# Index keys gathered already turned, and index scores as four 64x64 products

## The chip, the core and the metric

The kernel runs on one core of one Trainium2 chip. The metric is the device time of one execution in microseconds; the times given are medians of runs. TensorE is called PE in the rows, with PEld for its weight loads; VectorE is DVE, ScalarE ACT, GpSimd POOL, and SP is the engine that issues most of the plain DMAs.

## What is computed

One inference step of a two-layer decoder trunk. Each layer has three parallel groups of heads (an mLSTM, sparse attention that an indexer selects for, and an RWKV-7 mixer), one output projection and a feed-forward part. The layers run for a prompt of 1024 tokens and for 8 sample sequences of 8 new tokens each, whose past of 8192 keys lies in a paged cache (64 pages of 128 keys for each sequence). The change touches the index scores of the sample sequences alone:

```python
def index_scores(iq, iw, ik, mask):
    s = jnp.einsum('bthd,bsd->bths', iq.astype(jnp.float32), ik.astype(jnp.float32))
    s = jax.nn.relu(s * IDX_DIM ** -0.5)
    score = jnp.einsum('bths,bth->bts', s, iw.astype(jnp.float32) * IDX_HEADS ** -0.5)
    return jnp.where(mask[None], score, -jnp.inf)

def sample_dsa(q, k, v, iq, ik, iw, ck, cv, cik, page_table):
    ...
    ik_all = jnp.concatenate([cik[page_table].reshape(DB, past, IDX_DIM).astype(ik.dtype), ik], axis=1)
    ...
    sc = index_scores(iq, iw, ik_all, key_pos[None, :] <= q_pos[:, None])
    vals, idx = lax.top_k(sc, n_sel)
```

There are 8 index heads of width 64, 8 sequences and 8 new tokens of each, so 64 rows (head, token) of queries for each sequence, and 8192 old keys of width 64. All is in float32. The 256 best keys of each query are used later by the sparse attention.

## The kernel before

The program is a loop over the two layers; in it stand stages one after another, with a barrier of all engines between them. The first stage, `stage_front`, holds everything that the change touches. Its main work is the combined input projection: 72 **units**, each a block of 512 (or 80) output columns for one tile of 128 tokens, that is 8 matmuls over the 1024 inputs (line 405; for the tile of samples, line 403 puts two blocks of 256 columns side by side on the two column halves of the array). All units stand in one fixed order, and every engine walks the same list with its own `step(u)`: TensorE multiplies, ScalarE copies the result out (`evict`), VectorE rotates heads, TensorE turns some of them (`turn_out`), SP stores. The engines meet through semaphores only.

The index scores of the samples are dealt out among the units as **pieces** J. Before, a piece is one sequence with 1024 of its old keys (512 from the first half of the past and 512 from the second), so 64 pieces, then 8 small ones for the new keys; 4 pieces stand in each unit from unit 10 (`START`) on. For a piece:

- GpSimd gathers the keys with two indirect DMAs (line 383), one row of the table for each of 128 partitions. A row is 4 keys of 64 numbers (1 KB), so a gather moves 128 KB. Six buffers `ik` take turns; a gather into a used one waits for the turning that read it (`kt_p`).
- TensorE turns the keys with four transposes of 128x128 (line 440) into PSUM (`pt`), and VectorE and ScalarE copy them to `ikT` (lines 662, 663, 554, 555), so that the 64 index dimensions lie on partitions, the two halves of the past one above the other.
- TensorE multiplies them with a block-diagonal query tile (`iq_diag`, line 449: one matmul of 128 rows, 128 columns and 512 moving columns), ScalarE takes the relu (line 544).
- After every second piece TensorE sums over the heads with the weights in `pick` (line 464: 32 columns of the array each, four products beside one another), and after 8 pieces VectorE places the sums in the score row `s` (line 669).

A float32 matmul shows in the trace as two records. A transposition shows as one.

After the last piece VectorE searches the 256th best score with 32 counts over `s` (line 681), one in each of the following units, and TensorE adds up each count's two halves (line 492). After the search, in the last units and behind them, ranks and a page table are written. The gathers of keys and values in the later attention stage are those of line 2517.

Of the kernel before, what the change touches and what calls it, by code (L numbers as in the profile page):

```python
# [7 lines left out]
F32 = mybir.dt.float32  # L8
# [8 lines left out]
P = 128  # L17
# [106 lines left out]
SUB = 4  # L124
RUN = 4
# [23 lines left out]
def stage_front(nc, l, io, sc, const):  # L149
# [29 lines left out]

    def seq_of(J):  # L180

        return J % 2 * (DB // 2) + J % DB // 2
# [4 lines left out]
    with Stage(nc) as st:  # L187
# [17 lines left out]
        pages = st.sb("pages", [P, 2 * DB], I32)  # L205
        pf = st.sb("pages_f", [P, 2 * DB])
        lq = st.sb("layer_run", [P, 1])
        idx = st.sb("idx", [P, PIECES, 2 * DB], U32)
        ring = [st.sb(f"ik{n}", [P, 2, RUN, HD]) for n in range(RING)]
        qa = st.sb("iq_all", [P, 2, 4, NS])  # L210
        iq = st.sb("iq_diag", [P, DB, 2, IH, DT])
        ikn = st.sb("ik_new", [HD, NS])
        iwc = st.sb("iw_cols", [P, 2, DB])
        pk = st.sb("pick", [P, DB * (P + DT)])
        kt = [st.sb(f"ikT{b}", [P, 4, P]) for b in range(2)]
# [18 lines left out]
        pi = [st.ps(f"pi{i}", [P, 512]) for i in range(2)]  # L234
# [10 lines left out]
        (pages_l, idx_r, zeroed, i_loaded, iq_r, kt_p, kt_r, i_p, i_r, w_p, placed) = (st.sem(n) for n in (  # L245
            "pages_loaded", "idx_ready", "zeroed", "index_loaded", "iq_ready", "kT_psum", "kT_ready", "idx_psum", "relu_ready", "sum_psum", "score_placed"))
# [4 lines left out]
        with nc.Block() as block:  # L251
            @block.sync
            def _(sp):
# [77 lines left out]
                sp.dma_start(pages[:, :], io["pages"]).then_inc(pages_l, 16)  # L331
# [39 lines left out]
            @block.gpsimd  # L371
            def _(pool):
                pool.memset(iq[:, :, :, :, :], 0.0).then_inc(zeroed, 1)
                pool.memset(pk[:, :], 0.0).then_inc(zeroed, 1)
                pool.memset(pr[1][:, :], 0.0).then_inc(zeroed, 1)
                pool.wait_ge(idx_r, 1)
                for J in range(TURNED):
                    m, b = J // DB, seq_of(J)
                    if J >= RING:

                        pool.wait_ge(kt_p, J - RING + 1)
                    for f in range(2):
                        pool.indirect_dma_start(ring[J % RING][:, f, :, :].rearrange("p o d -> p (o d)"), None, table,  # L383
                                                bass.IndirectOffsetOnAxis(ap=idx[:, m, 2 * b + f:2 * b + f + 1], axis=0)).then_inc(got[J % RING], 16)

            @block.tensor
            def _(pe):
# [46 lines left out]
                def turn(J):  # L434
                    pe.wait_ge(got[J % RING], 32 * (J // RING + 1))
                    if J:
                        pe.wait_ge(kt_r, 2 * J)
                    for f in range(2):
                        for a in range(RUN // 2):
                            ins = pe.transpose(pt[f][:, a, :], ring[J % RING][:, f, 2 * a:2 * a + 2, :].rearrange("p e d -> p (e d)"), ident[:, :])  # L440
                    ins.then_inc(kt_p, 1)

                def score(J):
                    b = seq_of(J)
                    if J >= 2:
                        pe.wait_ge(i_r, J - 1)
                    if J < TURNED:
                        pe.wait_ge(kt_r, 2 * J + 2)
                        ins = pe.matmul(pi[J % 2][:, :], iq[:, b, :, :, :].rearrange("p a h t -> p (a h t)"), kt[J % 2][:, :, :], start=True, stop=True)
                    else:  # L450
                        ins = pe.matmul(pi[J % 2][0:HD, 0:NS], iq[0:HD, b, 0, :, :].rearrange("p h t -> p (h t)"), ikn[:, :], start=True, stop=True)
                    ins.then_inc(i_p, 1)

                def weigh(J):
                    m = J // DB
                    pe.wait_ge(i_r, J + 2)
                    if J % DB == 0 and m:
                        pe.wait_ge(placed, m)
                    if m < PIECES:
                        for f in range(2):  # L460
                            for k in range(2):
                                b = seq_of(J + k)
                                r = f * NS + b // (DB // 2) * 32
                                ins = pe.matmul(acc[r:r + 32, :], pk[:, b * P + r:b * P + r + 32], rl[(J + k) % 4][:, :], start=(J % DB == 0), stop=(J % DB == DB - 2))
                    else:
                        for k in range(2):
                            b = seq_of(J + k)
                            ins = pe.matmul(acc[:, 0:NS], pk[0:HD, b * P:(b + 1) * P], rl[(J + k) % 4][0:HD, 0:NS], start=(J % DB + k == 0), stop=(J % DB + k == DB - 1))
                    ins.then_inc(w_p, 2)
# [3144 lines left out]
```

## Time and profile before

| what | value |
|---|---|
| device time, median of 3 runs | 6515.59 us (6501.82 to 6523.53) |
| profiled execution, span | 6596.6 us |
| granted TensorE clock, mean over the span | 0.842 |
| PE busy (share of the span) | 5426.8 us (82%) |
| DVE busy | 2900.2 us (44%) |
| ACT busy | 1507.0 us (23%) |
| POOL busy | 494.9 us (8%) |

The span runs from the first to the last instruction of one profiled execution. Busy shares are means over stages of very different kinds. The granted clock is 1.0 for the 2.4 GHz level and 0.5 for the 1.2 GHz level. In a timeline row the numbers are the start, how long the merged instructions took, and at the end in brackets the idle time of the engine ahead of them with what ended it. The start of one row to the start of the next is what a row costs its engine when nothing is idle.

### The profile page before, as it was taken

How to read it: one execution, taken by the hardware profiler on the slowest of the kernel's cores; microseconds unless marked ns; L12 is line 12 of the kernel's file. 1: busy time of each engine (PE TensorE's matmuls, PEld its weight loads, DVE VectorE, ACT ScalarE, POOL GpSimd, SP SyncE). 2: the span in 40 equal slices, each digit the busy share in tenths (PEclk: the TensorE clock that was granted, in tenths of full speed). 3: DMA queues.
4: the chain of work that ended last, by engine and by line, in shares of the span. 5: the costliest groups of instructions: out<-in, count | busy, mean ns of one | idle time of the engine just before them, and what ended most of it. 6: DMA issues, size and time to landing. Idle time of an engine off the chain costs nothing. (4 is left out here: it accounts for less than half of the span.)

```text
span 6596.6 us, 62854 instructions
## 1 busy us (share of the span) xinstructions
PE 5426.8 (82%) x22562; PEld 3271.5 (50%) x22562; DVE 2900.2 (44%) x6756; ACT 1507.0 (23%) x3002; POOL 494.9 (8%) x522
## 2 busy tenths in 40 slices
PE   6999575475788899999989976745658989999997
PEld 4444353254566466654344434433545764666543
DVE  3366554377644233330043755544775432333201
ACT  3400222155333111100033002312553321111000
POOL 3400231000000000000033003300000000000000
PEclk9999566575879999999989996655658889999998
DMA  4231431200000331122132323311100023111122
GB/s 159 92 119 66 115 102 55 67 27 15 13 18 15 127 112 58 49 69 61 49 129 98 111 77 107 116 46 47 34 8 20 13 82 122 58 58 49 60 68 99
DMA packets 355053, 460.12 MB, mean 70 GB/s; under 512 B 72882, under 2 KB 258164, under 8 KB 354324
## 3 DMA queue, kind: packets, MB, share of 16 engines
q1 hardware_dynamic: 322020, 356.04, 16.6%
q0 software_dynamic: 32768, 100.70, 5.0%
q8 instruction: 148, 2.42, 0.2%
q14 instruction: 117, 0.96, 0.0%
HBM read 346.53 MB, written 120.25 MB: 71 GB/s over the span
## 5 line engine op out<-in xcount | busy, mean ns | idle before, releaser
L405 PE MATMUL pp<-w_in,nT 128*128 128x512 f32 x1792 | 815.6, 601 | 0.0
L3283 PE MATMUL pg<-nT,wgu 128*128 128x364 f32 (+1 forms) x2112 | 671.2, 471 | 15.7 <-DMA wgu<-in_w_up 15.7
L3283 PE MATMUL pu<-nT,wgu 128*128 128x364 f32 (+1 forms) x2112 | 665.1, 468 | 0.0
L3353 PE MATMUL pm<-w_down,hT 128*128 128x512 f32 x1408 | 610.5, 597 | 24.3 <-DMA hT<-scratch_hT 24.3
L3283 PEld LDWEIGHTS pg<-nT,wgu 128*128 128x128 f32 x2112 | 404.1, 191 | 260.9 <-issue 21.3
L3283 PEld LDWEIGHTS pu<-nT,wgu 128*128 128x128 f32 x2112 | 401.3, 190 | 242.3
L405 PEld LDWEIGHTS pp<-w_in,nT 128*128 128x128 f32 x1792 | 326.8, 191 | 388.5 <-issue 388.2
L3353 PEld LDWEIGHTS pm<-w_down,hT 128*128 128x128 f32 x1408 | 269.5, 192 | 364.8 <-issue 364.8
L3305 DVE TENSOR_SCALAR sig<-exp_neg 128x364 f32<-128x364 f32 x132 | 46.1, 349 | 681.2 <-ACT exp_neg L3294 681.2
L2517 POOL DMA_INDIRECT kv_sel<-in_cache_kv,kv_idx x256 | 247.2, 965 | 1217.8 <-DVE kv_idx L2660 995.9
L3306 DVE RECIPROCAL exp_neg<-sig 128x364 f32<-128x364 f32 x132 | 319.4, 2420 | 4.5
L3381 DVE TENSOR_TENSOR x_tile<-pm,x_tile 128x512 f32<-128x512 f32 x32 | 22.1, 692 | 612.9 <-PE pm L3353 612.9
L681 DVE TENSOR_SCALAR_CACHE_REDUCE area<-s,cand 128x4160 f32<-128x4160 f32 x62 | 281.9, 4546 | 2.2
L3294 ACT ACTIVATE exp_neg<-pg 128x364 f32<-128x364 f32 x132 | 62.3, 472 | 953.1 <-PE pg L3283 952.8
L383 POOL DMA_INDIRECT ik<-in_cache_idx_k,idx x256 | 242.9, 949 | 301.9 <-PE pt L440 249.8
L3145 PE MATMUL pm<-w_out,yT 128*128 128x512 f32 x512 | 226.5, 601 | 0.0
L2185 ACT ACTIVATE area<-score,cand 128x768 f32<-128x768 f32 (+2 forms) x192 | 198.0, 1032 | 117.5 <-DVE cand L2334 114.4
L537 ACT ACTIVATE proj<-pp 128x512 f32<-128x512 f32 (+1 forms) x130 | 71.1, 547 | 632.7 <-PE pp L405 572.6
L2528 PE MATMUL bank<-page_ranks,page_of_slot 64*128 64x130 f32 x512 | 137.7, 413 | 90.2 <-DVE slot_page L2652 61.2
L2124 PE MATMUL bank<-kT,qT 64*128 64x512 f32 (+3 forms) x384 | 179.6, 581 | 24.2 <-DVE mx L2304 24.1
L1808 PE MATMUL bank<-c_ident,lora_in 128*128 128x128 f32 x32 | 10.6, 433 | 212.8 <-ACT lora_in L1741 212.8
L2651 DVE TENSOR_SCALAR_CACHE_REDUCE seen<-bank,c_slots 128x128 f32<-128x128 f32 x256 | 89.5, 350 | 214.4 <-PE bank L2528 130.3
(678 smaller groups left out, 8072.6 us busy)
## 6 DMA issues: line engine op xcount, KB each, us to landing
w_in<-in_w_in SPq DMA_DIRECT2D x14, 2048.0 KB, 9.2
scratch_hT<-hT SPq DMA_DIRECT2D x44, 544.0 KB, 2.7
wgu<-in_w_gate SPq DMA_DIRECT2D x44, 512.0 KB, 3.9
wgu<-in_w_up SPq DMA_DIRECT2D x44, 512.0 KB, 5.1
w_down<-in_w_down SPq DMA_DIRECT2D x22, 1024.0 KB
hT<-scratch_hT SPq DMA_DIRECT2D x16, 1408.0 KB, 7.4
x_all<-scratch_x SPq DMA_DIRECT2D x27, 512.0 KB, 7.5
a_tile<-scratch_pa SPq DMA_DIRECT2D x18, 516.0 KB
```

Of the source, the lines that this page charges most:

```text
L383: pool.indirect_dma_start(ring[J % RING][:, f, :, :].rearrange("p o d -> p (o d)"), None, table, bass.IndirectOffsetOnAxis(ap=idx[:, m, 2 ...
L405: ins = pe.matmul(pp[u % 2][:, 0:cw], nT[:, k, t * P:(t + 1) * P], w[:, k, 0:cw], start=(k == 0), stop=(k == KT - 1))
L681: dve.tensor_scalar(hit, s[:, :], value, 0.0, ALU.is_ge, ALU.add, accum_out=cnt[:, k:k + 1]).then_inc(counted, 1)
L2124: pe.matmul(bk[n % 2][:, 0:cw], qT[e, kv // 2 * 2 + g, i * P:(i + 1) * P], kT[e, kv // 2, c0:c0 + cw], start=True, stop=True).then_inc(s_p, 1)
L2185: act.activation(rank[:, off[i]:off[i] + width(i)], acc[:, off[i]:off[i] + width(i)], ACT.Sign, bias=cand[:, n:n + 1].bitcast(F32), scale= ...
L2517: pool.indirect_dma_start(kv[n % RING][:, f, :], None, table, bass.IndirectOffsetOnAxis(ap=k_idx[:, token(n), f:f + 1], axis=0)).then_inc( ...
L2528: ins = pe.matmul(p_found[:, f, :], pick[n // 2 % 2][halves[n % 2], f * P:(f + 1) * P], rk[halves[n % 2], n // 2, :], start=True, stop=True)
L2651: chain(dve.tensor_scalar(seen[:, :], p_found[:, f, 0:PAGE], r1_col[:, f:f + 1], 0.0, ALU.is_lt, ALU.add, accum_out=off[:, token(n), f:f + ...
L3145: ins = pe.matmul(pm[t % 2][n][:, :], yT[t % 2][:, k, :], w[:, k, n * 512:(n + 1) * 512], start=(k == 0), stop=(k == KT - 1))
L3283: ins = pe.matmul(bank[:, 0:cw], wb[b][:, which, k, :], nT[:, k, c0:c0 + cw], start=(k == 0), stop=(k == KT - 1))
L3306: chain(dve.reciprocal(e[m % 2][:, 0:cw], sg[m % 2][:, 0:cw]))
L3353: ins = pe.matmul(pm[b][n][:, :], h[b][:, k, :], w[:, k, n * 512:(n + 1) * 512], start=(k == 0), stop=(k == FT - 1))
```

## The change

The index-key cache is handed to the program with each page transposed (64 rows of 128 keys; this is done on the host). A gather now fetches, for 128 partitions, one row of 128 keys (512 bytes): the 64 dimensions of one page of the first half of the past and of one page of the second half. It lands as the kernel needs it, so the transposes, the copies from PSUM and the `ik` buffers go. A piece is now two sequences (b and b + 4) with 2 x 512 keys each: two tiles `ikT` of four gathers each. There are 32 such pieces and 4 for the new keys, two in each unit from unit 11 on. The scores of a piece are four products of 64 rows and 64 columns, on the four quadrants of the array, and the sum over heads is two products of 64 columns. There are 26 tiles `ikT`, 10 of their own and 16 in the space of `area`, which is free once the inputs of the stage are normed.

```diff
-    table = io["cache_idx_k"].rearrange("l n (c o) d -> (l n c) (o d)", o=RUN)
-    RING = 6
+    table = io["cache_idx_kT"].rearrange("l n d k -> (l n d) k")
+    OWN = 10
+    RING = OWN + 16
     PIECES = 8
-    TURNED = PIECES * DB
-    NJ = TURNED + DB
-    START, RATE = 10, 4
+    GROUP = DB // 2
+    PAGED = PIECES * GROUP
+    NJ = PAGED + GROUP
+    PER = NPAGES // (2 * PIECES)
+    START, RATE = 11, 2
...
             def _(pool):
-                pool.memset(iq[:, :, :, :, :], 0.0).then_inc(zeroed, 1)
...
-                for J in range(TURNED):
-                    m, b = J // DB, seq_of(J)
-                    if J >= RING:
-                        pool.wait_ge(kt_p, J - RING + 1)
-                    for f in range(2):
-                        pool.indirect_dma_start(ring[J % RING][:, f, :, :].rearrange("p o d -> p (o d)"), None, table,
-                                                bass.IndirectOffsetOnAxis(ap=idx[:, m, 2 * b + f:2 * b + f + 1], axis=0)).then_inc(got[J % RING], 16)
+                for n in range(2 * PAGED):
+                    J, e = n // 2, n % 2
+                    m, b = J // GROUP, J % GROUP + e * GROUP
+                    if n == OWN:
+                        pool.wait_ge(normed, TILES)
+                    if n >= RING:
+                        pool.wait_ge(i_p, (n - RING) // 2 + 1)
+                    for k in range(PER):
+                        pool.indirect_dma_start(kt[n % RING][:, k * PAGE:(k + 1) * PAGE], None, table,
+                                                bass.IndirectOffsetOnAxis(ap=idx[:, b, PER * m + k:PER * m + k + 1], axis=0)).then_inc(got[n % RING], 16)
...
-                def turn(J):
-                    pe.wait_ge(got[J % RING], 32 * (J // RING + 1))
...
                 def score(J):
-                    b = seq_of(J)
                     if J >= 2:
-                        pe.wait_ge(i_r, J - 1)
-                    if J < TURNED:
-                        pe.wait_ge(kt_r, 2 * J + 2)
-                        ins = pe.matmul(pi[J % 2][:, :], iq[:, b, :, :, :].rearrange("p a h t -> p (a h t)"), kt[J % 2][:, :, :], start=True, stop=True)
...
+                        pe.wait_ge(i_r, 2 * J - 2)
+                    for e in range(2):
+                        b = J % GROUP + e * GROUP
+                        o = slice(e * HD, (e + 1) * HD)
+                        if J < PAGED:
+                            n = 2 * J + e
+                            pe.wait_ge(got[n % RING], 16 * PER * (n // RING + 1))
+                            for f in range(2):
+                                r = slice(f * HD, (f + 1) * HD)
+                                ins = pe.matmul(pi[J % 2 * 2 + f][o, :], iq[r, b, :, :].rearrange("p h t -> p (h t)"), kt[n % RING][r, :], start=True, stop=True)
...
                 def weigh(J):
...
                     if m < PIECES:
                         for f in range(2):
-                            for k in range(2):
-                                b = seq_of(J + k)
-                                r = f * NS + b // (DB // 2) * 32
-                                ins = pe.matmul(acc[r:r + 32, :], pk[:, b * P + r:b * P + r + 32], rl[(J + k) % 4][:, :], start=(J % DB == 0), stop=(J % DB == DB - 2))
...
+                            ins = pe.matmul(acc[f * NS:(f + 1) * NS, :], w, rl[J % 2 * 2 + f][:, :], start=(g == 0), stop=(g == GROUP - 1))
...
                 def piece(J):
                     score(J)
-                    if J + 2 < TURNED:
-                        turn(J + 2)
-                    if J and J % 2 == 0:
-                        weigh(J - 2)
+                    if J:
+                        weigh(J - 1)
```

VectorE and ScalarE lose `copy_kt`; VectorE's `place` becomes a plain copy of 512 columns, and the row numbers for the gathers (`idx`) are worked out in fewer, wider instructions.

On POOL the gathers of the stage stood like this before, at its start; `ik` is the buffer, `idx` the row numbers, 128x256 the numbers that one gather fetches, and x2 the two gathers of a piece:

```order
L373 MEMSET iq_diag 128x1024
L374 MEMSET pick 128x1088
L375 MEMSET proj_134 128x512
L383 DMA ik_148<-in_cache_idx_k,idx 128x256 x2
L383 DMA ik_149<-in_cache_idx_k,idx 128x256 x2
L383 DMA ik_150<-in_cache_idx_k,idx 128x256 x2
```

In the changed program the same place reads so; the tiles `ikT` are now the gathers' own targets:

```order
L369 MEMSET pick 128x288
L370 MEMSET proj_134 128x512
L382 DMA ikT_148<-in_cache_idx_kT,idx 128x128 x4
L382 DMA ikT_149<-in_cache_idx_kT,idx 128x128 x4
...
L382 DMA ikT_157<-in_cache_idx_kT,idx 128x128 x4
L382 DMA area<-in_cache_idx_kT,idx 128x128 x64
```

A gather fetches half as many numbers, and a layer has 256 of them where it had 128; the first 104 (40 and 64) need no tile a second time.

On TensorE one slice of a unit with two pieces behind it was this before (`pp` is the unit's own work, `pi` the score, `pt` the turning of a later piece, `p_score` the sum over heads):

```order
L405 MATMUL pp_176<-w_in_125,nT 128x512 x2
L449 MATMUL pi_182<-ikT_159,iq_diag 128x512
L440 MATMUL pt_180<-c_ident,ik_152 128x128 x2
L440 MATMUL pt_181<-c_ident,ik_152 128x128 x2
L464 MATMUL p_score<-relu_161,pick 32x512
L464 MATMUL p_score<-relu_162,pick 32x512
L464 MATMUL p_score<-relu_161,pick 32x512
L464 MATMUL p_score<-relu_162,pick 32x512
L405 MATMUL pp_176<-w_in_125,nT 128x512 x2
L449 MATMUL pi_183<-ikT_160,iq_diag 128x512
L440 MATMUL pt_180<-c_ident,ik_153 128x128 x2
L440 MATMUL pt_181<-c_ident,ik_153 128x128 x2
```

The same two sequences' keys stand in the changed program as one piece:

```order
L404 MATMUL pp_178<-w_in_125,nT 128x512 x4
L445 MATMUL pt_182<-ikT_154,iq_rows 64x512
L445 MATMUL pt_183<-ikT_154,iq_rows 64x512
L445 MATMUL pt_182<-ikT_155,iq_rows 64x512
L445 MATMUL pt_183<-ikT_155,iq_rows 64x512
L458 MATMUL p_score<-relu_163,pick 64x512
L458 MATMUL p_score<-relu_164,pick 64x512
```

The transposes are gone, the score waits for its own gathers (`got`) right ahead of it, and the unit's slices are twice as long.

## Rows read from the trace of the kernel before

**Rows 1.** The page's first line.
```profile
span 6596.6 us, 62854 instructions
```

**Rows 2.** Windows: length; busy PE, PEld, DVE, ACT, POOL; clock; DMA share; GB/s.
```profile
100.00:350.00 250.00, 250.00 (x1044) 116.37 (x1043) 92.22 (x274) 96.26 (x213) 104.45 (x111) 1.00 0.28 94
362.00:640.00 278.00, 272.80 (x793) 127.97 (x792) 204.51 (x224) 24.52 (x44) 0.00 (x0) 1.00 0.27 93
```

**Rows 3.** Waits of TensorE, 100 to 600 us: total us, times, longest.
```profile
PE p_score L492 <- DVE area L681: 5.2, 3, 2.0
```

**Rows 4.** Timeline of TensorE, one pair of pieces: start, us, what.
```profile
117.18 1.02 PE L449 MATMUL pi<-ikT,iq_diag 128*128 128x512 f32 x2
118.04 0.60 PE L440 MATMUL pt<-c_ident,ik 128*128 128x128 f32 x4
118.57 1.06 PE L464 MATMUL p_score<-relu,pick 128*32 128x512 f32 x8
119.57 1.98 PE L405 MATMUL pp<-w_in,nT 128*128 128x512 f32 x4
121.39 1.02 PE L449 MATMUL pi<-ikT,iq_diag 128*128 128x512 f32 x2
122.25 0.60 PE L440 MATMUL pt<-c_ident,ik 128*128 128x128 f32 x4
```

**Rows 5.** Timeline of POOL, the first gathers: start, us, what, wait.
```profile
32.40 1.09 POOL L383 DMA_INDIRECT ik<-in_cache_idx_k,idx  x1 [3.37 <-DVE idx L642]
...
46.35 0.95 POOL L383 DMA_INDIRECT ik<-in_cache_idx_k,idx  x1 [0.30 <-issue]
...
91.52 0.95 POOL L383 DMA_INDIRECT ik<-in_cache_idx_k,idx  x1 [0.30 <-issue]
```

**Rows 6.** The gathers of lines 383 and 2517: ns min/median/max.
```profile
L383 POOL DMA_INDIRECT ik<-in_cache_idx_k,idx x256: 940/945/1357, 32.4 to 3570.8; - x128
...
L2517 POOL DMA_INDIRECT kv_sel<-in_cache_kv,kv_idx x256: 940/946/1217, 713.9 to 4302.4; - x128
```

**Rows 7.** Timeline of POOL, layer 1.
```profile
3303.77 0.95 POOL L383 DMA_INDIRECT ik<-in_cache_idx_k,idx  x1 [4.75 <-DVE idx L642]
...
3306.28 1.31 POOL L383 DMA_INDIRECT ik<-in_cache_idx_k,idx  x1 [0.30 <-issue]
...
3318.31 0.95 POOL L383 DMA_INDIRECT ik<-in_cache_idx_k,idx  x1 [0.31 <-issue]
```

**Rows 8.** Timeline of DVE, layer 1, the same stretch.
```profile
3305.49 1.28 DVE L590 SCALAR_TENSOR_TENSOR xn<-s,stat,g_mix 128x1024 f32<-128x1024 f32 x1
```

**Rows 9.** DMA issues: line, engine, op, count, KB each, median us to landing.
```profile
page_ranks<-scratch_ranks SPq DMA_DIRECT2D x32, 128.0 KB, 2.8
```

**Rows 10.** Timeline of TensorE, the end of the index phase, layer 0.
```profile
338.49 1.08 PE L403 MATMUL pp<-w_in,nT 128*64 128x256 f32 x8
...
345.23 7.03 PE L405 MATMUL pp<-w_in,nT 128*128 128x512 f32 x16
352.19 0.66 PE L468 MATMUL p_score<-relu,pick 64*128 64x64 f32 x4
...
353.27 7.03 PE L405 MATMUL pp<-w_in,nT 128*128 128x512 f32 x16
```

**Rows 11.** Timeline of TensorE: matmuls of 64 array columns, of 64 rows.
```profile
54.22 3.67 PE L403 MATMUL pp<-w_in,nT 128*64 128x256 f32 x32
...
1342.24 1.36 PE L2114 MATMUL bank<-ikT,qT 64*128 64x512 f32 x8
```

**Rows 12.** Windows around TensorE's wait of 2.92 us before 84.70.
```profile
79.50:91.50 12.00, 7.54 (x44) 6.79 (x43) 6.42 (x39) 1.82 (x5) 0.96 (x1) 0.68 0.22 40
91.50:97.50 6.00, 6.00 (x11) 2.79 (x12) 0.84 (x2) 0.75 (x2) 2.84 (x3) 0.50 0.32 104
```

**Rows 13.** Timeline of DVE: the last tile's norm, layer 0.
```profile
76.93 1.28 DVE L590 SCALAR_TENSOR_TENSOR xn<-area,stat,g_mix 128x1024 f32<-128x1024 f32 x1
```

**Rows 14.** Timeline of TensorE: the first matmuls of 512 columns.
```profile
92.29 3.62 PE L405 MATMUL pp<-w_in,nT 128*128 128x512 f32 x4
```

More of the change, by code:

```diff
@@ L203, in stage_front @@
         x = [s[:, 0:D]] + [area[:, o // 4, o % 4 * D:o % 4 * D + D] for o in range(NT)]
[L205 to L209, printed above, removed]
+        pages = st.sb("pages", [P, DB, NPAGES // 2], I32)
+        pf = st.sb("pages_f", [P, DB, NPAGES // 2])
+        lq = st.sb("layer_row", [P, 1])
+        idx = st.sb("idx", [P, DB, NPAGES // 2], U32)
+        kt = [st.sb(f"ikT{n}", [P, 512]) for n in range(OWN)] + [area[:, n // 8, n % 8 * 512:n % 8 * 512 + 512] for n in range(RING - OWN)]
         qa = st.sb("iq_all", [P, 2, 4, NS])
-        iq = st.sb("iq_diag", [P, DB, 2, IH, DT])
+        iq = st.sb("iq_rows", [P, DB, IH, DT])
         ikn = st.sb("ik_new", [HD, NS])
         iwc = st.sb("iw_cols", [P, 2, DB])
-        pk = st.sb("pick", [P, DB * (P + DT)])
-        kt = [st.sb(f"ikT{b}", [P, 4, P]) for b in range(2)]
+        pk = st.sb("pick", [P, GROUP * (NS + DT)])
         rl = [st.sb(f"relu{b}", [P, 512]) for b in range(4)]
@@ L233, in stage_front @@
         pt = [st.ps(f"pt{i}", [P, 4, P]) for i in range(2)]
-        pi = [st.ps(f"pi{i}", [P, 512]) for i in range(2)]
+        pi = [st.ps(f"pi{i}", [P, 512])[:, :] for i in range(2)] + [pt[i][:, :, :].rearrange("p a n -> p (a n)") for i in range(2)]
         ptot, pfin = acc[:, 0:BITS + 1], acc[:, 64:72]
@@ new lines, in score @@
+                    for e in range(2):
[7 more added lines that the diff above has]
+                                ins = pe.matmul(pi[J % 2 * 2 + f][o, :], iq[r, b, :, :].rearrange("p h t -> p (h t)"), kt[n % RING][r, :], start=True, stop=True)
+                        else:
+                            ins = pe.matmul(pi[J % 2 * 2][o, 0:NS], iq[0:HD, b, :, :].rearrange("p h t -> p (h t)"), ikn[:, :], start=True, stop=True)
@@ L452, in score @@
                     ins.then_inc(i_p, 1)
                 def weigh(J):
-                    m = J // DB
-                    pe.wait_ge(i_r, J + 2)
-                    if J % DB == 0 and m:
+                    m, g = J // GROUP, J % GROUP
+                    pe.wait_ge(i_r, 2 * J + 2)
+                    if g == 0 and m:
                         pe.wait_ge(placed, m)
+                    w = pk[:, g * NS:(g + 1) * NS]
                     if m < PIECES:
                         for f in range(2):
-                            for k in range(2):
-                                b = seq_of(J + k)
-                                r = f * NS + b // (DB // 2) * 32
-                                ins = pe.matmul(acc[r:r + 32, :], pk[:, b * P + r:b * P + r + 32], rl[(J + k) % 4][:, :], start=(J % DB == 0), stop=(J % DB == DB - 2))
-                    else:
-                        for k in range(2):
-                            b = seq_of(J + k)
-                            ins = pe.matmul(acc[:, 0:NS], pk[0:HD, b * P:(b + 1) * P], rl[(J + k) % 4][0:HD, 0:NS], start=(J % DB + k == 0), stop=(J % DB + k == DB - 1))
@@ L469, in weigh @@
-                    ins.then_inc(w_p, 2)
+                            ins = pe.matmul(acc[f * NS:(f + 1) * NS, :], w, rl[J % 2 * 2 + f][:, :], start=(g == 0), stop=(g == GROUP - 1))
+                    else:
+                        ins = pe.matmul(acc[0:NS, 0:NS], w, rl[J % 2 * 2][:, 0:NS], start=(g == 0), stop=(g == GROUP - 1))
+                    ins.then_inc(w_p, 1)
                 def piece(J):
                     score(J)
-                    if J + 2 < TURNED:
-                        turn(J + 2)
@@ L672, in place @@
                     ins.then_inc(placed, 1)
                 def piece(J):
-                    if J + 2 < TURNED:
-                        copy_kt(J + 2)
-                    if J and J % DB == 0:
-                        place(J // DB - 1)
+                    if J > GROUP and J % GROUP == 1:
+                        place(J // GROUP - 1)
                 def count(k, value):
@@ L3590 @@
     arrays, io = {}, {}
-    host = {name: np.ascontiguousarray(inputs[name]) for name in INPUTS if name not in ("cache_k", "cache_v")}
+    host = {name: np.ascontiguousarray(inputs[name]) for name in INPUTS if name not in ("cache_k", "cache_v", "cache_idx_k")}
+    host["cache_idx_kT"] = np.ascontiguousarray(np.asarray(inputs["cache_idx_k"]).transpose(0, 1, 3, 2))
     host["cache_kv"] = np.concatenate([np.asarray(inputs[name]).reshape(DEPTH, -1, PAGE, KVH * HD) for name in ("cache_k", "cache_v")], axis=3)
```

95 lines of the change are left out of this document (27 added, 68 removed).

## The prediction

> **What bounds the kernel now.** I read the span first [rows 1], then cut the first stage of layer 0 into windows. From 100 to 350 us, the stretch of the index pieces, TensorE is busy for 250.00 of 250 us at a granted clock of 1.00, and POOL for 104.45 us [rows 2]. From 362 to 640 us, where VectorE searches the threshold, TensorE is busy for 272.80 of 278 us [rows 2], and its waits between 100 and 600 us add up to 5.2 us [rows 3]. So TensorE sets the length of this stage from 100 us on, and what matters is how much later or earlier it gets through the units that carry pieces; all that comes behind it moves along. Layer 1 runs the same program, with its first gather at 3303.77 [rows 7]; I work out layer 0, where it stands at 32.40 [rows 5], and double it.
>
> **What TensorE saves.** The timeline gives one pair of old pieces, start to start [rows 4]: score 0.86, turning 0.53, summing over heads 1.00, the unit's slice 1.82, score 0.86, turning 0.43 us. A slice behind another matmul of 128 columns costs 1.72 (the half of a score and of a slice is two records, 0.43 us a record), so the visit to 32 columns costs 0.10 more. Pieces cost 0.86 + 0.53 + 1.00 + 0.10 + 0.86 + 0.43 = 3.78 us for a pair.
>
> A new piece does the same keys. Its score is eight records of 512 columns on quadrants. Products on the two column halves run beside each other in the trace: 32 records of 256 columns took 3.6 us, 0.11 each, where a record of 256 columns alone would take 0.21 [rows 11]. So do products on the two row halves: a merged group of eight, four of 512 and four of 128 columns, took 1.29 us to the next start where one after another they would take 4 x 0.43 + 4 x 0.11 = 2.2 us [rows 11]. Four at once with 512 columns stands nowhere before, so I bound it: 0.86 us if all four run together, 3.44 if none do. I take 1.0, since both pairings show, and one change of shape costs 0.1. The sum over heads is four records on two column halves, 0.86 and 0.1 for the change of shape, and a third change back costs 0.1: together 2.1 us, between 2.0 and 4.6. TensorE alone would save 3.78 - 2.1 = 1.7 us for each of 32 pieces, 54 us a layer.
>
> The Trainium skill, "TensorEngine Tiling (Array Packing)", section "Tiling Modes", says that changing the tiling mode drains the engine, which speaks against three changes for every piece. The trace agrees that a change costs, and prices it at 0.1 us in [rows 4]. By the rule alone the saving would only be called smaller; by the rows it is 32 x 0.1 = 3 us less for the one extra change.
>
> **What POOL now has to do.** This is the term that decides. A gather takes 945 ns of POOL in the median for rows of 1 KB and 946 ns for rows of 2 KB, minimum 940 for both [rows 6], so its price goes with the 128 rows and not with their bytes. I take 945 for 512 bytes too; the bounds are 0.47 (all by bytes) and 0.95. Behind each stand 0.30 us of issue, also between gathers with no wait between them [rows 5]. The cadence is 1.25 us: twelve of them span 32.40 to 46.35, 11 steps of 1.27 with a first one of 1.39. The layer has 256 gathers instead of 128, so 256 x 1.25 = 320 us of POOL, where the whole stretch of pieces was some 260 us. A new piece needs eight gathers, 10.0 us. TensorE needs for it half a unit and its own work, 4 x 0.86 + 2.1 + 0.2 for turned heads = 5.7 us (8.3 if the quadrants don't overlap). Either is less than 10.0. POOL's lead does not last: the first piece cannot be scored before unit 10 and half of unit 11 are done, about 101 us (unit 10 starts at 92.29 or a little earlier at half clock [rows 14]), when POOL has filled six pieces. TensorE eats 5.7 us apiece from 101 and POOL delivers every 10.0 us from 48: they meet at piece 12. From there to piece 31 TensorE waits for gathers, about 4 us in each piece, and the projection's own units, queued behind the waiting score in its fixed order, wait with it; so does ScalarE's copying out, and nothing else fills TensorE.
>
> Two waits on POOL itself cost nothing. The 11th tile waits for the last norm, done at 78.2 [rows 13], and POOL comes there at 32.4 + 40 x 1.25 = 82.4. The 27th tile waits for piece 0 (101 us) and POOL comes there at 162.
>
> **The end of the pieces, layer 0.** First gather at 32.4 [rows 5]: the page numbers are a bigger load, the index arithmetic has fewer instructions, and I set both to nothing. Then:
> - 255 steps of 1.25: the last gather starts at 351.2.
> - VectorE's norms slow a gather that they fall upon: the one at 3306.28 took 1.31 us beside a norm that started at 3305.49 [rows 7, 8], 0.36 more. Seven more norms than before fall into the stream: 2.5 us, 353.7.
> - Landing: the trace gives no time for gathers; a load of 128 KB took 2.8 us [rows 9]: 356.5.
> - Piece 31's score 1.0, the sum of piece 30 1.0, four turned heads 0.6: unit 27 starts at 359.1. Before, it starts at 338.49 [rows 10]: **20.6 us later**.
> - Unit 27 has two small pieces and one large sum in place of four small pieces with two small sums, 6.7 us before [rows 10]; equal. Unit 28 gets pieces 34 and 35 (+1.0; 8.04 before [rows 10]) and unit 29 the last sum (+0.4): 1.4.
> - TensorE's clock: after a thin stretch (7.54 of 12 us busy, clock 0.68) it had 0.50 for the next 6 us, though busy throughout [rows 12]. With waits of 4 us in each 10 it will fall at times; the slack takes most of that, and I put 1 us for a slow spell that outlasts the last gather.
>
> That is 23 us a layer and 46 in both. From unit 30 on the units and counts are the same ones in the same order. The ranks come a unit later with respect to the units, but 9 units of 6.9 us still follow. VectorE's and ScalarE's removed copies cost nothing before, since TensorE was never idle in rows 2, and give nothing now.
>
> The span of the profiled execution is 6596.6 [rows 1], 1.2% over the median of 6515.6. The sum in the span is 6643. If the gather stream is as much shorter in a plain run, 321 us become 317, 4 us a layer: 23 - 4 = 19, twice is 38, and 6515.6 + 38 = **6554 us**. If the excess lies in short instructions with waits and not in long matmuls, the stream shrinks by more; if it lies elsewhere, by nothing (6562). A cadence of 1.32, that of layer 1's burst (14.54 us for 11 steps [rows 7]), adds 18 us a layer: 6590.
>
> **The rivals.**
> - *TensorE stays the bound (faster).* If POOL's price goes by bytes, the cadence is 0.47 + 0.30 = 0.77 us, a piece's gathers take 6.2, and the stream ends near 230 us, ahead of TensorE, which goes from 101 in steps of 5.7 to 285. Then the 54 us are a gain, less 1.4: 2 x 52.6, 6515.6 - 105 = 6410 us. Against it: 945 and 946 ns for sizes that differ by two [rows 6]. 12 in 100. The Trainium skill, "DMA: Bandwidth & Descriptors", section "Anatomy of one DMA — SWDGE (gpsimd) path", leans to this side: it calls descriptor generation small, with many emitted before the cost shows. By that rule more and smaller gathers would be almost free on POOL; the trace here disagrees, with 945 ns of every gather on POOL.
> - *The cadence is shorter in a plain run (no change).* Break-even is 23 / 255 = 0.09 us less, a cadence of 1.16; from 1.12 to 1.19 the time stays within 20 us of 6515. The 0.30 us between gathers is where it would come from; nothing in the trace shows it. 16 in 100, about 6512 us.
> - *TensorE's clock stays low (slower still).* At 0.5 a piece costs 11.4 us, over 10.0, and if each wait brings it back there, 20 pieces lose 1.4 us and the end some 5: 6554 + 2 x 33 = 6620. Against it: [rows 12] show 6 us of unbroken work at 0.50, and rows 2 show 1.00 from 100 us on. 6 in 100. Quadrants that don't overlap alone change nothing (8.3 is under 10.0).
>
> **How the numbers follow.** The forecast holds 66 in 100, with 6530 to 6590 as its own range (cadence 1.21 to 1.32). A measurement of this kernel cannot tell less than about 0.3%, 20 us, from no change. Slower is the forecast and the low clock, 72; no change 16; faster 12. The range of 6505 to 6595 leaves out the faster rival and the low clock, 18 in 100.
>
> **What would show it.** Line 382 with 512 gathers near 945 ns, a steady 1.25 us apart from about 32 to 352 us with no wait between them; POOL near 740 us busy; TensorE waiting some 4 us ahead of line 445 from the 13th piece on, released by DMA; unit 27 (line 402) starting near 359; slices of 100 to 350 no longer full. The four products of line 445 starting within a few hundredths of each other would show the quadrants at work. I am wrong if the gathers come faster than 1.16 us apart, if POOL waits for TensorE (`idx_psum`) instead, or if TensorE is still full up to 350 us.

## The result, and the profile after

The changed kernel took 6552.27 us in the median of four runs (6545.32 to 6574.98), the kernel before 6508.7 us in the median of four runs (the three of before and one more): a ratio of 1.0066, 95% interval [1.0043, 1.009]. It is slower by 43.6 us; the forecast was 6554 us, slower.

The page's first line and its engine line, and the gathers of line 382 (ns min/median/max, first and last start):

```profile
span 6543.2 us, 60932 instructions
PE 5351.6 (82%) x21956; PEld 3185.0 (49%) x22034; DVE 2786.3 (43%) x6484; ACT 1401.2 (21%) x2738; POOL 741.7 (11%) x776
...
L382 POOL DMA_INDIRECT area<-in_cache_idx_kT,idx x272: 940/944/1023, 86.9 to 3596.3; - x136
L382 POOL DMA_INDIRECT ikT<-in_cache_idx_kT,idx x240: 940/944/1899, 32.9 to 3586.3; - x120
...
DMA to landing us min/median/max: 2.4/2.5/6.3
```

PE, DVE and ACT are busy for less time than before, and the kernel is slower. POOL's busy time rose from 494.9 to 741.7 us, 247 us for 256 more gathers; a gather of 512-byte rows takes 944 ns, as those of 1 KB and 2 KB did [rows 6].

The two long windows of [rows 2] after the change (busy PE, PEld, DVE, ACT, POOL; clock; DMA share; GB/s):

```profile
100.00:350.00 250.00, 209.25 (x694) 68.47 (x692) 34.69 (x135) 43.06 (x79) 189.05 (x201) 0.93 0.27 77
362.00:640.00 278.00, 272.79 (x846) 129.32 (x845) 197.13 (x246) 24.87 (x48) 0.00 (x0) 1.00 0.29 101
```

TensorE was full from 100 to 350 us; now it idles for 40.75 of these 250 us, and its granted clock is 0.93 in the mean. The stretch behind (362 to 640) is as full as it was. The waits of TensorE from 100 to 600 us (total, times, longest), where [rows 3] had the last row alone:

```profile
PE pt L445 <- DMA area<-in_cache_idx_kT,idx: 13.2, 5, 3.3
PE pi L445 <- DMA area<-in_cache_idx_kT,idx: 11.6, 4, 2.9
PE pi L445 <- DMA ikT<-in_cache_idx_kT,idx: 10.7, 4, 6.2
PE pt L445 <- DMA ikT<-in_cache_idx_kT,idx: 8.6, 4, 3.3
PE p_score L480 <- DVE area L640: 5.2, 3, 2.0
```

Seventeen waits for gathers, 44.1 us. A piece while the lead lasts, in TensorE's timeline, beside the pair of old pieces of [rows 4] and the bounds of [rows 11]:

```profile
150.56 1.09 PE L445 MATMUL pi<-area,iq_rows 64*64 64x512 f32 x8
151.57 1.08 PE L458 MATMUL p_score<-relu,pick 128*64 128x512 f32 x4
152.58 0.70 PE L404 MATMUL pp<-w_in,nT 128*128 128x512 f32 x1
```

Eight records of the score take 1.01 us to the next start, where one after another they would take 8 x 0.43 = 3.44 us: all four quadrants work at once. The old score of two records took 0.86. The sum over heads takes 1.01. POOL's timeline, at the start and the end of layer 0 and at the start of layer 1 ([rows 5, 7] before), and a norm of DVE beside it (as [rows 8]):

```profile
32.93 1.09 POOL L382 DMA_INDIRECT ikT<-in_cache_idx_kT,idx  x1 [4.32 <-DVE idx L612]
35.57 0.94 POOL L382 DMA_INDIRECT ikT<-in_cache_idx_kT,idx  x1 [0.30 <-issue]
36.82 1.58 POOL L382 DMA_INDIRECT ikT<-in_cache_idx_kT,idx  x1 [0.30 <-issue]
...
355.63 0.94 POOL L382 DMA_INDIRECT area<-in_cache_idx_kT,idx  x1 [0.30 <-issue]
...
3273.10 0.95 POOL L382 DMA_INDIRECT ikT<-in_cache_idx_kT,idx  x1 [5.43 <-DVE idx L612]
...
36.30 1.28 DVE L562 SCALAR_TENSOR_TENSOR xn<-s,stat,g_mix 128x1024 f32<-128x1024 f32 x1
```

POOL never stops for another engine between its first and last gather of layer 0. The gather at 36.82 took 1.58 us beside the norm at 36.30; the seven gathers of layer 0 that a norm falls upon took 1.26 to 1.77 us, 3.9 us more in sum than seven at 0.944. TensorE's first wait and the end of the pieces, layer 0 (where [rows 10] had unit 27 at 338.49 and unit 29 at 353.27), and unit 27 of layer 1:

```profile
191.43 1.97 PE L445 MATMUL pi<-ikT,iq_rows 64*64 64x512 f32 x4 [6.22 <-DMA ikT<-in_cache_idx_kT,idx]
...
348.10 1.08 PE L445 MATMUL pi<-ikT,iq_rows 64*64 64x512 f32 x4 [1.35 <-DMA ikT<-in_cache_idx_kT,idx]
349.10 1.08 PE L458 MATMUL p_score<-relu,pick 128*64 128x512 f32 x4
...
353.74 1.08 PE L445 MATMUL pt<-area,iq_rows 64*64 64x512 f32 x4
358.15 1.77 PE L445 MATMUL pt<-area,iq_rows 64*64 64x512 f32 x4 [3.33 <-DMA area<-in_cache_idx_kT,idx]
359.84 1.97 PE L458 MATMUL p_score<-relu,pick 128*64 128x512 f32 x4
...
362.35 1.95 PE L402 MATMUL pp<-w_in,nT 128*64 128x256 f32 x16
...
376.93 7.03 PE L404 MATMUL pp<-w_in,nT 128*128 128x512 f32 x16
...
3603.63 2.34 PE L402 MATMUL pp<-w_in,nT 128*64 128x256 f32 x16
```

The second half of the last piece's score starts at 358.15, 2.52 us after the last gather started. Behind eight of the seventeen waits TensorE runs at its low level (1.2 GHz) for a moment: from 358.20 to 361.70 us the granted clock is 0.53, and four records take 1.97 or 1.77 us instead of 1.08. Behind the other nine, such as one of 3.29 us before 278.10, it stays at 1.00.

These rows also show where TensorE waits: in the middle of a score. The first half of a piece (the first of its two sequences, row 353.74) is multiplied as soon as its four gathers are there, the second half (row 358.15) waits for its own four. A half alone has two of the four quadrants at work, and its four records take 1.00 us to the next start (348.10 to 349.10), as long as all eight do together. So a score that is split by a wait costs TensorE 2.0 us and not 1.0. The last norm starts at 78.25 and the first matmuls of 512 columns stand at 93.53 ([rows 13, 14] had 76.93 and 92.29).

### The profile page after: what moved, and what is told of

It is laid out like the page before. It is cut to its first block and busy times, and to the rows that moved or that the text cites. A ratio compares the mean times of both kernels' runs of the same rounds, so it can differ in the third digit from the quotient of the medians.

```text
span 6543.2 us, 60932 instructions
## 1 busy us (share of the span) xinstructions
PE 5351.6 (82%) x21956; PEld 3185.0 (49%) x22034; DVE 2786.3 (43%) x6484; ACT 1401.2 (21%) x2738; POOL 741.7 (11%) x776
## 5 line engine op out<-in xcount | busy, mean ns | idle before, releaser
L382 POOL DMA_INDIRECT area<-in_cache_idx_kT,idx x272 | 257.2, 945 | 82.9 <-issue 82.9
L382 POOL DMA_INDIRECT ikT<-in_cache_idx_kT,idx x240 | 235.2, 980 | 82.3 <-issue 72.5
L604 DVE COPY tT<-p_turn 128x512 f32<-128x512 f32 (+2 forms) x72 | 37.7, 524 | 449.2 <-PE p_turn L430 440.0
```

What stands on the lines that cost most here:

```text
L382: pool.indirect_dma_start(kt[n % RING][:, k * PAGE:(k + 1) * PAGE], None, table, bass.IndirectOffsetOnAxis(ap=idx[:, b, PER * m + k:PER * ...
```

## Experiments

The theory is that of the prediction: the number of gathers on POOL, 256 a layer instead of 128, sets the end of the pieces, and TensorE's own saving is hidden behind it. The rivals: something else in the new work of TensorE (quadrants, changes of shape, a low clock) slows it, or the difference lies elsewhere. A third, that it is the bytes and not the count, is met by rows64 and two_dims below. In half_gathers and rows64 half of the old keys are left out, as their expectations say.

**base: the kernel before, profiled again.** The first profile's span lay 1.2% above the median; this one says where that excess was.

> The kernel before, unchanged, for a second profile of it. The span of the first profile was 6596.6 us where its plain runs take 6502 to 6524, and its attention stage behind the first stage lasted some 396 us in layer 0 where the changed kernel's profile has 346, although that stage's code is the same in both. If that was one execution's own trouble, this profile has a span near 6510 and an attention stage near 346. If the change itself shortens that stage, it is near 396 again and the span near 6597. In both cases the gathers of line 383 stay at 945 ns and TensorE is full from 100 to 350 us.

It took 6515.29 us (one run), with a span of 6513.5. From 100 to 350 us TensorE is full, as in the first profile. Its unit 27 (line 403) of both layers, the first gather of layer 1, and all gathers:

```profile
342.54 1.08 PE L403 MATMUL pp<-w_in,nT 128*64 128x256 f32 x8
...
3271.89 0.95 POOL L383 DMA_INDIRECT ik<-in_cache_idx_k,idx  x1 [4.29 <-DVE idx L642]
...
3577.83 1.08 PE L403 MATMUL pp<-w_in,nT 128*64 128x256 f32 x8
...
L383 POOL DMA_INDIRECT ik<-in_cache_idx_k,idx x256: 941/947/1719, 32.6 to 3539.5; - x128
```

Gathers are no shorter in the shorter execution (947 ns, 945 before). From its first to its last matmul, the attention stage behind the first stage took 395.8 and 393.5 us (layers 0 and 1) in the first profile, 361.7 and 348.8 in this one: 78.8 us of the 83.1 us between the two spans. So nearly all of the first profile's excess lay in the attention stage of that one execution, and not in the gathers. That stage took 346 to 362 us in all the later profiles, with kernels that don't differ there; what makes it vary stays open, and it is why spans of single profiles are compared by stage below. The first stage varies too: unit 27 of layer 0 starts at 342.54 here and at 338.49 in the first profile, with first gathers at 32.61 and 32.40.

**half_gathers: the changed kernel with 128 gathers a layer.** An odd piece scores the tiles of the even piece ahead of it.

```diff
-                for n in range(2 * PAGED):
-                    J, e = n // 2, n % 2
+                for n in range(PAGED):
+                    J, e = n // 2 * 2, n % 2
...
-                            n = 2 * J + e
+                            n = J // 2 * 2 + e
```

> The changed kernel with half its gathers: every odd piece reads the tiles of the even piece ahead of it, so 128 gathers a layer and wrong scores for half the sequences. Theory (POOL's gathers set the pace, 1.25 us each): a piece's gathers now cost 5.0 us of POOL, less than TensorE's 5.7 to 5.9, so TensorE becomes full from 100 us on, unit 27 starts near 290 instead of 362 and both layers together save about 145 us against the changed kernel: near 6405. Rival (TensorE or the order of its waits is the bound, the gathers are hidden): no change, near 6552. Rival (the clock is the cost): between, with a clock of 1.00 and a saving under 30 us.

It took 6383.62 us (6377.88 to 6399.21), ratio to before 0.982 [0.9804, 0.9837]. Window and unit 27:

```profile
100.00:350.00 250.00, 250.00 (x949) 96.31 (x949) 71.91 (x230) 51.38 (x96) 72.48 (x77) 1.00 0.22 68
...
282.90 1.95 PE L402 MATMUL pp<-w_in,nT 128*64 128x256 f32 x16
```

TensorE is full at a clock of 1.00, no wait for a gather is left, and unit 27 starts 79 us earlier than after the change. Unit 11 starts at 100.25 in this run, so a piece with its half unit costs (282.90 - 100.25) / 32 = 5.71 us. Unit 27 was expected near 290 and the time near 6405; both came lower. The new work on TensorE is as cheap as it was priced; the number of gathers takes all of that saving away, and more.

**double_score: every product of the score issued twice.** If POOL sets the pace, more TensorE work is free.

```diff
                                 r = slice(f * HD, (f + 1) * HD)
+                                pe.matmul(pi[J % 2 * 2 + f][o, :], iq[r, b, :, :].rearrange("p h t -> p (h t)"), kt[n % RING][r, :], start=True, stop=True)
                                 ins = pe.matmul(...)
```

> The changed kernel with each of the four score products issued twice in a row into the same place; the result is the same. TensorE's work grows by about 0.9 us a piece, 29 us a layer. Theory (TensorE waits some 4 us for the gathers of each piece): hidden in that wait, unit 27 starts where it did, within 2 us, and the time stays within 10 us of 6552. Rival (TensorE is the bound): 58 us more, near 6610. If the clock's low spells matter, the fuller TensorE could even be a few us faster.

It took 6554.66 us (6536.99 to 6564.92), ratio 1.0066 [1.0047, 1.0086], the ratio of the changed kernel. Each second issue of a score that no wait splits took 0.99 us to the next start; where a wait splits the score into halves it took 0.96 us for each half. Unit 27 starts at 360.55, 1.8 us earlier than without it. Window, waits for gathers, the last gather of layer 0 and unit 27:

```profile
100.00:350.00 250.00, 231.06 (x937) 78.94 (x935) 34.00 (x135) 43.12 (x79) 189.04 (x201) 1.00 0.26 77
...
PE pt L445 <- DMA area<-in_cache_idx_kT,idx: 7.7, 5, 1.7
PE pi L445 <- DMA area<-in_cache_idx_kT,idx: 4.7, 4, 1.3
PE pt L445 <- DMA ikT<-in_cache_idx_kT,idx: 4.4, 3, 1.5
PE pi L445 <- DMA ikT<-in_cache_idx_kT,idx: 3.6, 3, 1.3
...
354.59 0.94 POOL L382 DMA_INDIRECT area<-in_cache_idx_kT,idx  x1 [0.30 <-issue]
...
360.55 1.95 PE L402 MATMUL pp<-w_in,nT 128*64 128x256 f32 x16
```

The added work lies in what were waits (20.4 us are left of 44.1), and the granted clock is 1.00 where it was 0.93: the work that fills the waits costs nothing, and the slow spells behind them are gone. Of the 1.8 us, 1.0 is not the work's doing: in this execution the first gather starts at 31.84 and not 32.93, and so the last one at 354.59 and not 355.63. Counted from the last gather, unit 27 starts after 5.96 us instead of 6.72, with the second issues of the last half score in it.

**gathers_twice: the old kernel with 240 gathers a layer.** The old layout, transposes and copies stay; from piece 8 on every gather is issued once more into spare space.

```diff
+                    if J == 8:
+                        pool.wait_ge(normed, TILES)
                     for f in range(2):
+                        if J >= 8:
+                            c = J % RING * 512 + f * 256
+                            pool.indirect_dma_start(area[:, 0, c:c + 256], None, table,
+                                                    bass.IndirectOffsetOnAxis(ap=idx[:, m, 2 * b + f:2 * b + f + 1], axis=0)).then_inc(got[J % RING], 16)
                         pool.indirect_dma_start(ring[J % RING][:, f, :, :].rearrange("p o d -> p (o d)"), None, table,
...
```

> The kernel before with its old layout, its transposes and its copies, in which every gather from piece 8 on is issued a second time into spare space that nothing reads: 240 gathers a layer instead of 128, the output unchanged. Theory (a gather's price on GpSimd sets the pace once there are some 256 of them): from about 97 us, when the first turned piece frees a buffer, POOL does pieces 6 and 7 in 5 us and then 56 pieces of four gathers at 1.25 us, 280 us; the last gather starts near 381, lands near 384, and unit 27 starts near 389 instead of 342.5, 46 us a layer later; twice is 92, so about 6598 us (6585 to 6615), TensorE no longer full from 110 us on, and the wait of line 441's turning is the one that DMA ends. Rival (what slowed the changed kernel was something else in it: the quadrants, the mode changes, the piece order): the old kernel has room for the gathers and stays within 10 us of 6506.

It took 6619.65 us (6606.14 to 6623.49), ratio 1.0164 [1.0147, 1.0182]. The last gather of layer 0, the window, the wait and unit 27:

```profile
382.28 0.95 POOL L389 DMA_INDIRECT ik<-in_cache_idx_k,idx  x1 [0.30 <-issue]
...
100.00:350.00 250.00, 210.05 (x813) 90.73 (x812) 74.52 (x215) 81.56 (x177) 186.94 (x198) 0.98 0.38 124
...
PE pt L446 <- DMA ik<-in_cache_idx_k,idx: 45.3, 36, 3.6
...
403.02 1.08 PE L409 MATMUL pp<-w_in,nT 128*64 128x256 f32 x8
```

More gathers alone slow the old kernel in the same way, without a quadrant in it. The last gather came as worked out (381), but the expectation put unit 27 five microseconds behind it and missed the rest of unit 25 and all of unit 26, which stand behind the last turning in the fixed order; so 6620 and not 6598.

**rows64: gathers of 64 partitions.** The prediction said that a gather's price "goes with the 128 rows". This asks it directly.

```diff
-                        pool.indirect_dma_start(kt[n % RING][:, k * PAGE:(k + 1) * PAGE], None, table,
-                                                bass.IndirectOffsetOnAxis(ap=idx[:, b, PER * m + k:PER * m + k + 1], axis=0)).then_inc(got[n % RING], 16)
+                        pool.indirect_dma_start(kt[n % RING][0:HD, k * PAGE:(k + 1) * PAGE], None, table,
+                                                bass.IndirectOffsetOnAxis(ap=idx[0:HD, b, PER * m + k:PER * m + k + 1], axis=0)).then_inc(got[n % RING], 16)
...
-                                r = slice(f * HD, (f + 1) * HD)
+                                r = slice(0, HD)
```

> The changed kernel with gathers of 64 partitions in place of 128, still 256 a layer; the second half of the past is not fetched and the first half's keys stand in for it, so half of the keys are left out. It tells what POOL's 945 ns go by. If by rows: about 470 ns a gather, a cadence of 0.77 us, eight gathers in 6.2 us, the last landing near 32 + 255 x 0.77 + 3 = 231 us, TensorE full from 100 to 350 us, and 6384 us as with half the gathers of 128 rows. If each gather has a fixed price: 945 ns, cadence 1.25, unit 27 near 362 and 6552 us as the changed kernel. In between (a fixed part and a part by rows): a cadence of about 1.0, 288 us, unit 27 near 295 to 300.

It took 6543.02 us (one run). The gathers, and unit 27:

```profile
L382 POOL DMA_INDIRECT area<-in_cache_idx_kT,idx x272: 899/904/1026, 85.2 to 3587.9; - x136
L382 POOL DMA_INDIRECT ikT<-in_cache_idx_kT,idx x240: 899/906/1814, 32.1 to 3578.2; - x120
...
345.27 0.90 POOL L382 DMA_INDIRECT area<-in_cache_idx_kT,idx  x1 [0.30 <-issue]
...
352.63 1.95 PE L402 MATMUL pp<-w_in,nT 128*64 128x256 f32 x16
```

Half the rows save 40 of 944 ns. The price is almost all a fixed one for each gather, at rows of 512 bytes and 64 or 128 of them. The last gather starts 10.4 us earlier (0.8 of it because the first does), and unit 27 at 352.63, 9.7 us earlier. The gathers move half the bytes here, and the time stays near that of the changed kernel: it is the count that is paid for. All products now read the same 64 rows, so only two quadrants work and a score takes 1.87 us (144.13 to 146.00); that too lies in what were waits.

**two_dims: rows of two dimensions.** If gathers are paid by the piece, bigger ones are the answer. The same transposed cache is read as rows of 1 KB, two dimensions of a page each, with 32 rows a page: a gather fetches a page of both halves of the past for two sequences, and a layer has 128 gathers. The dimensions of a tile are then split over its 1 KB rows, so a piece's score is two accumulating products on each of four row groups of 32 rows.

```diff
-    table = io["cache_idx_kT"].rearrange("l n d k -> (l n d) k")
+    table = io["cache_idx_kT"].rearrange("l n (d z) k -> (l n d) (z k)", z=2)
...
+                    for z in range(2):
+                        for q in range(4 if J < PAGED else 2):
+                            r = slice(QR * q, QR * q + QR)
...
+                                ins = pe.matmul(pi[q][o, :].rearrange("p (k n) -> p k n", n=PAGE), w, keys, start=(z == 0), stop=(z == 1))
```

> A version meant to beat both: the same transposed cache, read as rows of 1 KB that hold two of the 64 dimensions, so one gather of 128 rows fetches four pages (two halves, two sequences) and a layer needs 128 gathers, as before the change. A score is now two products of 32 rows on each of the four row groups, one after the other, 1.8 us a piece instead of 1.0. Theory (the count of gathers is what the change lost by): POOL needs 5.0 us a piece and TensorE about 6.5, TensorE is full from 100 us on, unit 27 starts near 307, and the time is near 6508 - 60 = 6450, faster than both. Rival (gathers into four row groups or products of 32 rows cost more than the rows of before show): over 6500.

It took 6456.33 us (6453.65 to 6462.38), ratio to before 0.9927 [0.9911, 0.9944]: faster than both kernels. The window and unit 27:

```profile
100.00:350.00 250.00, 250.00 (x1131) 93.21 (x1131) 44.17 (x187) 90.35 (x160) 89.81 (x95) 0.99 0.31 90
...
318.82 1.95 PE L406 MATMUL pp<-w_in,nT 128*64 128x256 f32 x16
```

TensorE is full from 100 to 350 us, and the gathers, with all the bytes of the changed kernel in half the number, take 946 ns each. A piece with its half unit costs (318.82 - 108.76) / 32 = 6.56 us, as expected (6.5). Unit 27 was expected near 307: unit 11 starts at 108.76 and not near 100, behind a wait of 9.2 us of TensorE for VectorE before 96.48, ahead of the pieces (3.3 us in half_gathers). A piece's score is 16 records, four row groups beside one another and four passes behind one another, 1.88 us from 203.35 to the sum over heads at 205.23.

**paired: the scores of two pieces together.** Two successive pieces write different column halves, so eight products can run at once.

```diff
-                def score(J):
-                    if J >= 2:
-                        pe.wait_ge(i_r, 2 * J - 2)
+                def score(J0):
+                    if J0 >= 2:
+                        pe.wait_ge(i_r, 2 * J0)
+                    for z in range(2):
+                        for J in (J0, J0 + 1):
...
-                    score(J)
+                    if J % 2 == 0:
+                        score(J)
```

> The version with 1 KB rows of two dimensions and 128 gathers a layer, with the scores of two pieces issued together: sixteen products of 32 rows and 64 columns, eight of them able to run at once on four row groups and two column halves. Where the four row groups alone took 1.88 us for a piece, two pieces together should take about 2.0 us, 0.9 us less for each of 32 pieces: 28 us a layer, 57 us in both, so 6456 - 57 = about 6400 us (6390 to 6425), with 16 records of line 445 starting within 1.1 us of each other in each pass. Rival (eight products at once share what feeds the array, or the pair's relus come too late for the next pair): the pair takes 3.8 us or TensorE waits for ScalarE, and the time stays near 6456.

It took 6388.31 us (6384.59 to 6395.7), ratio to before 0.9817 [0.9801, 0.9834]. The score of two pieces (three of its rows) with the sum behind it, the window, and unit 27:

```profile
155.20 0.65 PE L451 MATMUL pi<-area,iq_rows 32*64 32x512 f32 x2
...
155.24 0.65 PE L451 MATMUL pt<-area,iq_rows 32*64 32x512 f32 x2
155.68 0.59 PE L451 MATMUL pi<-area,iq_rows 32*64 32x512 f32 x2
...
157.10 1.08 PE L465 MATMUL p_score<-relu,pick 128*64 128x512 f32 x4
...
100.00:350.00 250.00, 250.00 (x1214) 99.70 (x1213) 71.08 (x227) 92.54 (x163) 88.61 (x94) 1.00 0.32 97
...
287.03 1.95 PE L406 MATMUL pp<-w_in,nT 128*64 128x256 f32 x16
```

Thirty-two records take 1.90 us to the next start, what sixteen took in two_dims. Unit 27 starts at 287.03. The time lies just under the expected range (6390 to 6425). With all keys in place this version comes within 5 us of half_gathers: the layout's whole saving on TensorE is there once the gathers are few.

## Why the prediction was right

It was right in sign and size, and in the mechanism: POOL's stream of gathers ends the stretch, and TensorE waits for it. Some of its reasons were wrong, and that the time came within 2 us is in part luck.

- *POOL's cadence decides*: shown from three sides. Fewer gathers give 6384, more work on TensorE costs nothing, and more gathers slow the old kernel too. The mean step of the stream in layer 0 was (355.63 - 32.93) / 255 = 1.266 us; 1.25 and the slowing by norms made 1.26 (321.3 / 255) in the prediction. What is missing there is the norms: 0.36 us was put for each of seven, 2.5 in all, from the one row of [rows 8]; they cost 3.9.
- *The price's reason*: "its price goes with the 128 rows and not with their bytes" is half wrong. It goes with neither: 904 ns with 64 rows, 944 with 128, both of 512 bytes, and 946 with 128 rows of 1 KB. The number taken, 945, was right all the same, since the new gathers have 128 rows like those of [rows 6]; those rows could not tell a price by rows from a fixed one. The Trainium skill, "DMA: Bandwidth & Descriptors", section "Anatomy of one DMA — SWDGE (gpsimd) path", calls descriptor generation small, with many emitted before the cost shows. The runs agree so far as 64 more rows cost 40 ns. That does not make a gather cheap: POOL itself is held for about 0.9 us by each.
- *TensorE's price of a piece*: 2.1 us was taken, 2.02 measured (1.01 and 1.01), and 5.7 us with its half unit against 5.71 in half_gathers. Quadrants run four at once, the good end of the bounds.
- *Where they meet*: piece 12 was forecast, the first wait came in piece 14; the first score started at 105.05 and not 101. "Waits of some 4 us in each piece" were 2.6 us in the mean (44.1 in 17). From 191.43 to 358.15 the pieces 14 to 31 came 9.8 us apart, the cadence of POOL; of that TensorE was busy for (166.7 - 37.9) / 17 = 7.6 us and not 5.7. Two things fill the difference. The prediction took 1.0 us for a score also where TensorE waits; there the wait splits it in two halves of 1.0 us each, 1.0 us more. The other 0.9 us is an estimate of what the low clock costs, what is left of 7.6 - 5.7 (the mean granted clock of this stretch is 0.91). double_score agrees: there the clock is 1.00, and in the 14 steps from the second half of one score (217.06) to that of the last (357.08) TensorE is busy for 121.06 / 14 = 8.6 us a piece, which is 5.7, 1.0 for the split and 1.9 for the two second issues. As forecast the slack takes the slow records.
- *Unit 27 20.6 us later*, and 1 us for the clock: against base it is 19.8 us later in layer 0 (362.35 and 342.54), against the first profile 23.9 (338.49): two executions of one kernel differ by 4.1 us there. In layer 1, counted from each kernel's first gather, it is 330.53 and 305.94, 24.6 later. The forecast put it 326.7 us behind the first gather; it was 329.4 and 330.5. About 1.4 of that is the stream's length (the norms), and 1.6 the slow records at 358.15 and 359.84, priced at 1 beside these 326.7; the landing took 0.3 less than was put.
- *1.4 us more in units 28 and 29*: unit 29 of layer 0 is 19.6 us later than in base (376.93 and 357.32) and unit 30 20.0 us (384.42 and 364.41), so this term was next to nothing there.
- *46 us for two layers, cut to 38*: the cut was the wrong step. It supposed that the gather stream is 1.2% shorter outside the first profile. base shows gathers as long as there, and the excess in the attention stage. From the end of the feed-forward part ahead to the first matmul of the attention stage, layer 1 took 658.9 us in base and 683.0 after, 24.1 more; layer 0's attention starts at 678.6 and 697.1, 18.4 later. Together they are 42.5 us, near the uncut sum and the 43.6 us between the medians. That 6554 met 6552 is luck in part: the median of before fell by 6.9 us with its fourth run, and the wrong cut had taken 8 us off.

Of the rivals, "TensorE stays the bound" is what half_gathers and paired made true by other means, at 6384 and 6388 us; its price had been 6410. Against "the cadence is shorter in a plain run" stands the changed kernel's profile itself: its span of 6543.2 us is that of the plain runs, and its steps are 1.25 us. "TensorE's clock stays low" came true in part only: the clock fell behind eight of seventeen waits and rose again each time before the next one. The Trainium skill, "TensorEngine Tiling (Array Packing)", section "Tiling Modes", says that a change of mode drains the engine. The new score of two passes takes 0.15 us more than two records of 0.43; that leaves room for such a drain, but no run here sets it apart.

## What to carry to other kernels

Before work is moved from compute engines into a gather's layout, count the gathers, multiply by the engine's price of one, and set the result beside the stretch that they must fit into: here 128 fitted (160 of 260 us) and 256 did not. When gathers are paid apiece, widen what one fetches, even at the price of more products (two_dims), and then pack the products (paired). Work on an engine that waits was free here as long as it fitted into the wait (double_score), so a saving there is worth nothing until the wait is gone.

## What the runs showed of the hardware

- An indirect DMA held POOL for 904 ns with 64 rows of 512 bytes, 944 with 128 rows of 512 bytes and 946 with 128 rows of 1 KB, and 0.30 us passed between two of them with no wait. The data landed 2.5 us after the issue in the median with 128 rows of 512 bytes, 2.8 with 128 rows of 1 KB (two_dims).
- Eight float32 products of 32 rows, 64 columns and 512 moving columns ran beside one another: thirty-two records in 1.90 us, little more than four records one after another (0.43 each).
- A gather beside a norm of VectorE (`SCALAR_TENSOR_TENSOR` of 128x1024) took 1.26 to 1.90 us instead of 0.94 (the changed kernel).
- With more work in the waits TensorE's granted clock was 1.00 and not 0.93 between 100 and 350 us (double_score), and unit 27 started 0.8 us sooner behind the last gather.
- Two float32 products on two of the four quadrants (64 rows and 64 columns each, 512 moving columns) took 1.00 us to the next start, four on all of them 1.01.
